# Hybrid recurrence/attention/Fourier step: reordered work around the recurrence and the start of attention

**Profile.** The page is one execution under the profiler, slowest core; times in us unless marked ns, Lnnn a source line. Parts: engine busy times, 40 slices in busy tenths (PEclk is TensorE's granted clock), DMA queues, the critical chain, the costliest instruction groups (busy, mean ns, idle before and its releaser), DMA issues.

```text
span 3406.3 us, 43900 instructions
## 1 busy us (share of the span) xinstructions
PE 3143.8 (92%) x18496; PEld 2984.6 (88%) x18496; DVE 1355.4 (40%) x1777; ACT 1129.8 (33%) x2080; POOL 699.2 (21%) x404
## 2 busy tenths in 40 slices
PE   5799999789999999999988999988899999999999
PEld 1299998778888999999988999877888899999999
DVE  1254565455554211121235566545556431022121
ACT  1323334566554311010123333446655432011010
POOL 0021211111111122333232111110111112333332
PEclk9899999999999999999999999999999999999999
DMA  8310100100001111111330111010000020121131
GB/s 320 123 33 29 42 30 32 50 15 28 29 22 46 56 32 47 66 47 39 129 121 27 35 36 34 27 51 15 28 29 22 26 75 29 47 65 47 38 112 68
DMA packets 52116, 182.59 MB, mean 54 GB/s; under 512 B 5584, under 2 KB 12752, under 8 KB 49232
## 3 DMA queue, kind: packets, MB, share of 16 engines
q1 hardware_dynamic: 28800, 92.29, 8.9%
q10 hardware_dynamic: 23120, 87.49, 6.7%
HBM read 149.35 MB, written 30.41 MB: 53 GB/s over the span
## 4 chain that ended last, share of the span: by engine, by line
PE 79%; DVE 9%; ACT 6%; DVEq 3%; issue 2%; ACTq 1%; DMA 1%
PE ps L337 58%; PE ps L543 3%; PE ps L391 3%; PE ps L517 2%; PE ps L518 2%; PE ps L433 2%; PE ps L530 1%; DVEq L1362 1%; DVE a_at L1370 1%; DVE stat L1485 1%; DVE a_kb L1350 1%; PE ps L481 1%; DVE b_qs L1465 1%; PE ps L599 1%; DVE a_kf L1349 1%
## 5 line engine op out<-in xcount | busy, mean ns | idle before, releaser
L337 PE MATMUL ps<-h_hi,w_hi 128*128 128x384 f32 x3648 | 1253.1, 344 | 73.7 <-DVE h_lo L1288 26.7
L337 PE MATMUL ps<-h_hi,w_lo 128*128 128x384 f32 x3648 | 1235.4, 339 | 0.0
L337 PE MATMUL ps<-h_lo,w_hi 128*128 128x384 f32 x3648 | 1234.9, 339 | 0.0
L337 PEld LDWEIGHTS ps<-h_hi,w_hi 128*128 128x128 f32 x3648 | 698.8, 192 | 85.9 <-issue 76.5
L683 POOL CAST w_hi<-w_raw 128x1024 fp32r<-128x1024 f32 x200 | 201.0, 1005 | 2665.4 <-PE ps L337 2660.3
L337 PEld LDWEIGHTS ps<-h_hi,w_lo 128*128 128x128 f32 x3648 | 698.6, 192 | 0.9 <-issue 0.5
L337 PEld LDWEIGHTS ps<-h_lo,w_hi 128*128 128x128 f32 x3648 | 696.9, 191 | 0.0
L685 POOL TENSOR_TENSOR w_lo<-w_raw,w_hi 128x1024 fp32r<-128x1024 f32 x200 | 498.0, 2490 | 16.0
L1120 ACT ACTIVATE m_g<-ps 128x384 f32<-128x384 f32 x144 | 70.7, 492 | 763.6 <-PE ps L337 754.2
L1485 DVE TENSOR_REDUCE stat<-ps 128x1 f32<-128x1152 f32 (+1 forms) x144 | 177.9, 1235 | 272.0 <-PE ps L518 272.0
L1567 DVE TENSOR_TENSOR m_p<-ps,m_g 128x384 f32<-128x384 f32 x96 | 53.5, 558 | 476.3 <-PE ps L337 476.3
(11 more groups left out here) (228 smaller groups left out, 3665.2 us busy)
## 6 DMA issues: line engine op xcount, KB each, us to landing
w_raw<-in_w_full SPq DMA_DIRECT2D x152, 512.0 KB, 3.5
ada_slabs<-in_ada_w ACTq DMA_DIRECT2D x16, 1536.0 KB, 8.3
w_raw<-in_w_half SPq DMA_DIRECT2D x48, 256.0 KB, 2.6
x_res<-x_keep ACTq DMA_DIRECT2D x16, 576.0 KB, 8.5
out_x_new<-X ACTq DMA_DIRECT2D x16, 576.0 KB, 2.8
X<-in_x_t ACTq DMA_DIRECT2D x1, 4608.0 KB, 18.1
x_keep<-X ACTq DMA_DIRECT2D x1, 4608.0 KB, 13.3
y_keep<-a_y ACTq DMA_DIRECT2D x8, 576.0 KB, 2.8
```

The lines of the kernel that those rows point to most:

```text
L337: mm = pe.matmul(ps[:, bank, 0:TILE], w[:, slot, k, :], r[:, k, cols_of(t)], start=(k == 0 and i == 0), stop=(k == kt - 1 and i == 2))
```

**Old kernel.**

| | before |
|---|---|
| median of 3 runs | 3406.92 us (3406.38 to 3407.22) |
| profiled execution, its own time | 3408.08 us |
| its span in the profile | 3406.3 us |
| TensorE matmul busy | 3143.8 us (92%) |
| VectorE busy | 1355.4 us (40%) |
| ScalarE busy | 1129.8 us (33%) |
| GpSimd busy | 699.2 us (21%) |

**Computes.**

```python
for l in range(DEPTH):
    h = rms_norm(x, norm_g) * (1 + scale) + shift
    qa, ffa, fba, ia, za, qb, kb, vb, zb, uc, zc, gts = split(h @ w_in)
    # A: S_t = diag(f_t) S_{t-1} + k_t v_t^T,  o_t = S_t^T q_t, forward and backward
    y_a = rms_norm(o_fwd + o_bwd, hgrn_g) * silu(za)
    # B: two softmaxes per head
    q_b = axial_rope(rms_norm(qb, qn_g)); k_b = axial_rope(rms_norm(kb, kn_g))
    o_b = (softmax(q1 k1) - lam * softmax(q2 k2)) @ v
    y_b = rms_norm(o_b, sub_g) * (1 - lam_init) * silu(zb)
    y_c = fourier_mix(uc) * silu(zc)
    merged = g0 * (y_a @ w_br_a) + g1 * (y_b @ w_br_b) + g2 * (y_c @ w_br_c)
    x = x + gate * (merged @ w_out)
```

**Patch.** Values are transposed before level 0 instead of after it, and a projection tile stands behind every level. The last head computes its gate tiles first; the attention's head sums, root of the query norm and rotation are issued inside that head; ScalarE loads the table for logarithm and exponential once there. The last key scaling is issued one level earlier. In attention the first tile of a head goes ahead of the previous head's output sums. Buffers change their places to allow it.

```diff
-A_GAPS = ("diag", "vtok", "level1", "level2", "level3", "level4", "level5", "ktb", "ub", "ub", "out",
-          "sum", "sum", "sum", "sum")
-A_LAST_GAPS = ("diag", "vtok", "level1", "level3", "level4", "level5", "ktb", "ub", "ub", "sum", "sum", "sum")
+A_GAPS = ("diag", "level0", "level1", "level2", "level3", "level4", "level5", "level6", "ktb", "ub", "ub",
+          "out", "sum", "sum", "sum")
+A_LAST_GAPS = ("diag", "level0", "level1", "level2", "level3", "level4", "level5", "level6", "ktb", "ub", "ub",
+               "sum")
...
-        units += [("diag", 0, g) for g in range(3)]
-        for lev in range(LEVELS):
-            units += [("level", lev, g) for g in range(3)]
-            if lev == 0:
-                units += [("vtok", 0, g) for g in range(3)]
+        units += [(k, 0, g) for k in ("diag", "vtok") for g in range(3)]
+        units += [("level", lev, g) for lev in range(LEVELS) for g in range(3)]
...
 # a_gap: the tiles of the last head
-            names = [("B", 0, j) for j in range(3)] if last else [("A", h + 1, j) for j in (1, 0, 2, 3)]
-            tiles = [(name, t) for name in names + [("A", h, 4)] for t in range(NT)]
+            gate = [("A", h, 4)]
+            names = gate + [("B", 0, j) for j in range(3)] if last else \
+                [("A", h + 1, j) for j in (1, 0, 2, 3)] + gate
+            tiles = [(name, t) for name in names for t in range(NT)]
...
 # TensorE, recurrence
-                        gap = a_gap(h, point)
-                        if h + 1 == HEADS and point == "out":
-                            values_turned(l, 0)
-                        for n, (name, t) in enumerate(gap):
+                        if last and point == "level5":
+                            head_sums(l, 0, 0)
+                        if last and point == "ub":
+                            head_sums(l, 0, 1)
+                            rotated(l, 0, 0)
+                        for name, t in a_gap(h, point):
                             tile(l, name, t)
-                            if h + 1 == HEADS and point == "sum" and n < 2:
-                                rotated(l, 0, n)
-                        if h + 1 == HEADS and point == "level2":
-                            head_sums(l, 0, 0)
-                        if h + 1 == HEADS and point == "ktb":
-                            head_sums(l, 0, 1)
+                        if last and point == "ub":
+                            rotated(l, 0, 1)
...
 # TensorE, attention
                     scores(pos, 0)
+                    if pos == 0 and h == 0:
+                        values_turned(l, 0)
+                    what, t = FIRST_GAP[pos]
+                    tile(l, gap_block(h, what), t)
                     if pos == 0 and h:
                         output_sums(l, h - 1)
-                    what, t = FIRST_GAP[pos]
-                    tile(l, gap_block(h, what), t)
...
 # ScalarE, recurrence
             def root_tiles(l, h):
-                act.preload_act_table_set("natural_log_exp_and_others")
...
                         mix(l, h, 0)
-                        mix(l, h, 1)
                         gap_read(l, h, "diag")
...
-                    if kind == "level" and g == 0 and lev and lev + 1 < LEVELS:
+                    if kind == "level" and g == 0 and lev + 1 < LEVELS:
                         mix(l, h, lev + 1)
+                    if last and (kind, lev, g) == ("level", 5, 0):
+                        head_rstd(l, 0, 0)
...
-                        if last and lev == 2:
+                        if last and lev == 1:
                             act.preload_act_table_set("natural_log_exp_and_others")
-                            head_rstd(l, 0, 0)
                     if g == 2 and kind == "ktb":
+                        if last:
+                            act.dma_start(b_rope[:, :, :], rope).then_inc(rope_in, 16)
...
+                    if g == 2 and kind == "ub":
                         if last:
                             head_rstd(l, 0, 1)
-                    if g == 2 and kind == "ub":
+                            act.wait_ge(a_mm, a * UNITS + (unit_at["uf", 0, 2] + 1))
+                            fetch_cache(l, 0)
                         gap_read(l, h, "ub")
...
                 if last:
-                    act.dma_start(b_rope[:, :, :], rope).then_inc(rope_in, 16)
-                    fetch_cache(l, 0)
-                    read_values(l, 0)
                     fetch_cache_v(l, 0)
+                    high_parts(l, 0, 0)
+                    root_tiles(l, h)
+                    gap_read(l, h, "sum")
+                    high_parts(l, 0, 1)
                 else:
                     states_in(l, h + 1)
                     gap_read(l, h, "out")
-                root_tiles(l, h)
-                gap_read(l, h, "sum")
+                    act.preload_act_table_set("natural_log_exp_and_others")
+                    root_tiles(l, h)
+                    gap_read(l, h, "sum")
...
 # ScalarE, attention
                     exponentials(pos, 0)
-                    if pos == 0 and h:
-                        output_rstd(l, h - 1)
...
+                    if pos == 0 and h == 0:
+                        read_values(l, 0)
                     read_tile(l, h, *FIRST_GAP[pos])
+                    if pos == 0 and h:
+                        output_rstd(l, h - 1)
+                    if pos == 0 and h == 0:
+                        y_store(l, HEADS - 1)
...
 # VectorE, recurrence
-                    if lev:
+                    if 0 < lev < 6:
                         k_up(lev)
                     q_up(lev)
+                    if lev == 5:
+                        k_up(6)
...
-                if not last:
+                if last:
+                    dve.drain()
+                    silu_z(l, h, a_kd, a_q)
+                    normed(l, 0, 0)
+                else:
                     gates(l, h + 1, 0)
...
 # VectorE, attention
                     greatest(pos, 0)
+                    if pos == 0 and h == 0:
+                        low_parts(l, 0, 1)
+                        a_scaled(l, HEADS - 1)
+                        a_gated(l, HEADS - 1)
...
 # VectorE, between recurrence and attention
-                dve.wait_ge(a_mm, ((l + 1) * HEADS - 1) * UNITS + (unit_at["out", 0, 2] + 1))
-                normed(l, 0, 0)
                 turned(l, 0, 0)
                 normed(l, 0, 1)
-                a_scaled(l, HEADS - 1)
                 turned(l, 0, 1)
-                a_gated(l, HEADS - 1)
                 low_parts(l, 0, 0)
-                low_parts(l, 0, 1)
```

More of the change, by code:

```diff
@@ L70, in weight_order @@
     order += [a_block(0, j) for j in range(4)]
-    for h in range(HEADS):
-        order += [a_block(h + 1, j) for j in (1, 0, 2, 3)] if h + 1 < HEADS else qkv(0)
-        order += [a_block(h, 4)]
+    for h in range(HEADS - 1):
+        order += [a_block(h + 1, j) for j in (1, 0, 2, 3)] + [a_block(h, 4)]
+    order += [a_block(HEADS - 1, 4)] + qkv(0)
     for h in range(HEADS):
@@ L149, in mixer_kernel @@
     ident, ones, head_ones, rot_m = (sq_c[:, i, :] for i in range(4))
+    off_b = off_s + EXT
     a_f = [[at(f"a_{d}{i}", [P, T], F32, o) for d, o in zip("fb", offs)]
-           for i, offs in enumerate(((off_s + EXT, off_s + EXT + UNIT), (off_y, off_y + UNIT)))]
+           for i, offs in enumerate(((off_b, off_b + UNIT), (off_y, off_y + UNIT)))]
     a_k = [[at(f"a_k{d}{i}", [P, T], F32, o) for d, o in zip("fb", offs)]
[L155 to L158, removed]
+           for i, offs in enumerate(((off_b + 2 * UNIT, off_x + 7 * UNIT),
+                                     (off_b + 3 * UNIT, off_b + 4 * UNIT)))]
+    km_at = (off_y + 2 * UNIT, off_s)
+    a_km = [at(f"a_km{i}", [P, T], F32, o) for i, o in enumerate(km_at)]
+    a_ktb, a_ktf = (at(f"a_kt{d}", [P, CH, P], F32, o) for d, o in zip("bf", km_at))
+    a_v = at("a_v", [P, CH, P], F32, off_y + 3 * UNIT)
+    a_at = at("a_at", [P, T], F32, off_y + 4 * UNIT)
+    a_sb = at("a_sb", [P, CL, P], F32, off_y + 5 * UNIT)
     a_q = at("a_q", [P, T], F32, off_y + 6 * UNIT)
-    a_at = at("a_at", [P, T], F32, off_y + 7 * UNIT)
+    a_kd = at("a_kd", [P, T], F32, off_y + 7 * UNIT)
     a_q2 = at("a_q2", [P, 2 * T], F32, off_x)
@@ L167, in mixer_kernel @@
     a_vt = at("a_vt", [P, T], F32, off_x + 6 * UNIT)
[L168 to L172, removed]
+    a_sf = at("a_sf", [P, CL, P], F32, off_b + 5 * UNIT)
+    a_fin = at("a_fin", [P, 2, P], F32, off_b + 5 * UNIT + 4096)
     assert EXT + 5 * UNIT + 4096 + 1024 <= nc.sbuf_usable_end - off_s
@@ L403, in recurrence @@
                 a = l * HEADS + h
+                last = h + 1 == HEADS
                 for i, (kind, lev, g) in enumerate(units):
@@ L787, in z_tile @@
                 act.wait_ge(*done(l, name, t))
-                act.activation(a_z[:, cols_of(t)], seen(l, name, t), ACT.Copy)
-                act.activation(a_sq[:, cols_of(t)], seen(l, name, t), ACT.Sigmoid).then_inc(free(l, name, t), 1)
```

(21 more changed lines are left out.)

**Forecast.** TensorE was taken to bound the kernel; per layer, 44 us of waits and 4 us of clock returned, less 8 us of new waits, net 40 us, 80 us over two layers: 3327 us, range 3298 to 3360 us.

**After the run.** The kernel now needs 4.2% less time.

The kernel after takes 3263.57 us (median of 4 runs, 3262.92 to 3265.95) against 3407.07 us before (3406.38 to 3407.76): 143.5 us less, a ratio of 0.958 with a 95% interval of 0.9564 to 0.9597. The forecast was 3327 us with a range of 3298 to 3360 us: the direction was right, the gain 1.8 times the 80 us forecast.

The account below looks back on a forecast made before the run.

Parts of the forecast that it names:

- the recurrence: Value and key transposes, per layer: 11 us of a 12.2 us wait and 7 us of an 8.5 us wait would be returned.
- the output sums: Tile behind attention's output sums, waiting 12.7 us per layer for the root: placed ahead of them, 10 us returned.
- the move of the norms: First attention scores, waiting 11.1 us for low parts: most of norm, rope and split moves under last head's tiles, 9 us.
- five waits: Value transposes, key transposes, first scores, output sums and weight transposes in one layer: 44 us returned per layer.
- the clock: Transition, 40 us at granted clock 0.83: fewer stalls should return perhaps 4 us per layer.
- new waits: Last head: 8 us per layer lost, from ScalarE's in-order queue and fewer tiles following level 6.
- the table loads: Before the weight transposes, head 0: early sigmoids keep one table loaded, returning 7 of 10.6 us per layer.
- the slower kernel: ScalarE's queue holds TensorE in the last head over 50 us per layer: about 3425 us; slower by over 0.2%: 0.03.

**Why the prediction had the direction right and the size wrong.**

**Main cause.** The kernel is 143.5 us faster because TensorE no longer idles in short repeated waits in the recurrence and in attention, and because that idleness had also put its clock down. Idle time fell by 103.4 us and the busy time of the same 18496 matmuls by 40.9 us. Three parts bring nearly all of it: with the recurrence's reordering, the tile ahead of the output sums and the single table load, but without the move of the norms, the kernel took 3265.65 us against 3263.57 for the whole change.

**Right: which waits would go.** The prediction named five waits in one layer, at the value transposes, the key transposes, the first scores' low parts (the remainders of the split keys and queries), the output sums and the weight transposes. Four are gone from the trace after; the last is down from 10.6 to 1.0 us.

**The step that failed: the clock was sized at 4 us per layer,** to be returned in the transition to attention, the one stretch in which a low clock had been read (0.83). It measured 20 us per layer, five times that (40.9 us of busy time over two layers), and not there: the transition's shortfall is 6.8 us of full-speed work before and 7.2 us after. Mean granted clock times span says the same of the whole: (1 - 0.973) x 3406.3 = 92 us of full-speed time were lost before, (1 - 0.986) x 3262.0 = 46 us after. The low stretches lay all along the recurrence and attention, and rows of 40 us already show them in the kernel before:

```profile
200.00:240.00 40.00, 36.96 (x226) 0.96 0.09 27
680.00:720.00 40.00, 34.75 (x175) 0.84 0.02 7
760.00:800.00 40.00, 32.08 (x178) 0.91 0.09 31
880.00:920.00 40.00, 34.99 (x193) 0.91 0.09 31
```

The row of 0.96 comes once in each of the four heads of the recurrence. Over the first layer, 200 to 1040 us, such rows add up to 30 us of full-speed work lost before and 9 us after. In stretches of 2 us the clock read 0.82, 0.50 and 0.83 behind a 3.0 us wait at the value transposes. That idleness is the cause was shown in the recurrence, by filling its two repeated waits with matmuls that nobody reads: 13 us less (3394.31 against 3407.08) with 352 matmul instructions more, and a mean granted clock of 1.00 in the recurrence in place of 0.98 and 0.97. In attention no wait was filled by itself; there the clock rose where waits were taken away. The Trainium skill ("TensorE: Matmul & The Clock Gate", Part 1) says that the array runs at half or full rate according to how busy it has lately been; the trace agrees, with 0.50 as its lowest reading in these rows.

**Under-sized as well: the waits.** The prediction counted 44 us per layer returned and 8 us of new waits, 36 us net; idle time fell by 51.7 us per layer. The five named waits held 55 us, and 54 us of them went, 10 more than counted. Small waits that the prediction did not name, of 0.4 to 2.3 us each, gave another 8 us. New waits came to about 10.6 us. So the miss of 32 us per layer is about half clock (20 for 4) and half waits (52 for 36).

**By part: the table loads.** They were put at 7 us per layer, by the wait that names them. One added load alone gave 41.2 us, 20.6 per layer: the wait before the weight transposes fell by 19.2 us over two layers, the other waits named with ScalarE by some 7, and the busy time by 14.5, since the clock was low there too (0.84 in a stretch of 40 us, 1.00 with the one load). The Trainium skill ("ScalarE: Activation LUTs", Table sets) says that a logarithm and then an exponential need one load, as one set holds both. The trace of before agrees only where that set is already in place: at the roots of head 0 of attention, behind a sigmoid, there are 24 loads of 1.28 us, one for each call, and at the same two lines in the other heads, behind a request for the set by name, there are none. With the one load added, none are left in head 0 either.

**By part: the recurrence,** 18 us per layer for value and key transposes. Its reordering alone gave 64.4 us, 32.2 per layer: 23 of idle time and 10 of busy time.

**Nearly right, but not additive: the output sums,** 10 us per layer. Putting the tile ahead of them alone gave 23.8 us, 11.9 per layer, because the roots, still with table loads, then held up the second exponential (9.0 to 21.3 us of waits). With one table that wait is back at 9.0 us: the three parts together gave 12.0 us more than their sum.

**Right in size: the move of the norms is worth almost nothing.** The prediction set 9 us of gain per layer against 8 us of new waits, net 1. Measured: 2.1 us over two layers, within the spread of the runs. The 22.6 us wait for the low parts goes, and so do smaller ones of 4.5 and 4.1 us; 8.6 us for the state updates, 6.6 us for a bank that holds attention's values and some 5 us before the first scores come instead. The prediction saw the new waits in ScalarE's queue; the largest stands in VectorE's. The chain of waits of the kernel after shows it:

```profile
554.71 6.00 DMA b_rope<-in_rope
...
560.74 1.23 DVE b_q L1461
...
564.18 1.62 PE ps L449 x6
```

VectorE now stands at the query's rotation until its table lands, and the state updates are behind it in the same queue. An earlier load of that table was not tried.

**Not met: the slower kernel.** The prediction's way to a slower kernel was a last head that holds TensorE for over 50 us per layer; its new waits are about 10. (Against 44 us returned, 50 us would have given 3419 us; the prediction gives 3425 without the working.)

By the parts, per layer: 32.2 for the recurrence, 11.9 + 6.0 for the sums with their interaction, 20.6 for the tables, 1.0 for the norms, 71.7 us in all, against the 40 forecast.

**What to carry to other kernels.**

Read the granted clock row by row over the whole layer, and in stretches of a few us behind each repeated wait, before pricing it: here one row of 40 us had been read, others stood at 0.84 and 0.91, and idle time of 103 us took another 41 us of busy time with it. Before a large rearrangement, look for the same engine switching between two function tables in one loop: one instruction that asks for the common set was worth 41 us of the 143. And time parts of a change together as well as singly, since a part can look smaller while another's fault stands behind it.

**What was not expected of the hardware.**

Waits of equal length did not do the same to the clock. In the kernel before, seven of eight waits of 3.0 us at the value transposes were followed by readings near 0.5, and one by 1.00; five of six waits of 2.8 to 2.9 us at the key transposes were followed by 1.00, and one by 0.61 and 0.54. Once the value transposes' waits had been filled, a 2.8 us wait at the key transposes that had left the clock at 1.00 was followed by 0.54 and 0.61. Filling that one place of the two gave 3.5 us, within the interval of no change, and filling both 13 us: the mean granted clock of the recurrence read 1.00 only when neither repeated idle place was left. What decides at which of two equal waits the clock falls stays open.
